# GpSimd's place for the adaptive-weight loads in the recurrent heads: behind the key products, in front of the first updates' middles

## The chip, the cores and the metric

The kernel runs on the eight NeuronCores of one Trainium2 chip, each core on one element of the batch. The cores exchange nothing. A core has five engines with queues of their own: TensorE (PE in the rows, its weight loads PEld), VectorE (DVE), ScalarE (ACT), GpSimd (POOL) and SyncE (SP). Semaphores order them. Loads that cast float32 to bfloat16 are issued by GpSimd, the others by SyncE, and both use the core's 16 DMA engines. The metric is the device time of the slowest core, in microseconds.

## The reference

Two trunk layers work on 2048 latent tokens of width 1024, with a context prefix of 256 tokens. Each is a pre-norm mixer with a shift, a scale and a gate from the conditioning vector c: `adaln(c) = silu(c) @ ada_w + ada_b`, split in three. The first layer runs four differential softmax attention heads beside four bidirectional HGRN2 heads, the second a gated MLP beside short convolutions.

A recurrent head takes q, a value i and two raw gates, one for each direction. With f = lb + (1 - lb) sigmoid(f_raw), the key is k = 1 - f and the log decay g = log f. In chunks of 64 tokens, with G the running sum of g:

```
o     = (q k^T with exp(G_t - G_s), masked) v + (q exp(G)) S
S_new = exp(G_last) S + (k exp(G_last - G))^T v
```

Both directions start from the final states over the context. Their outputs are added, normalised, gated and multiplied by the output weights. The shift, scale and gate of the second layer, and the gate of the first, depend on c alone. They are needed only behind the recurrent heads, and the kernel computes them during these heads.

## The kernel before

Each core goes through six stages: adaptive products of the first layer, projections, attention, recurrent heads (`*_hgrn`), the second layer's MLP part (`*_tail`) and its convolution part with the output (`*_conv`). The change is in the recurrent heads, which lie between about 540 and 860 us.

The four heads are cut into five pairs of blocks each, 20 pairs in all. Pair p of a head holds block p of the forward direction and block (5 - p) mod 5 of the backward one. Block 0 has the 256 context tokens, the other four have 512 each. The work runs in steps. In step s the engines handle gates of pairs s + 1 and s + 2, decays and keys of pair s, and state products of pair s - 1. What an engine does in a step is a tuple of names in `HGRN_STEP`, and `hgrn_order` turns it into the engine's order for all steps; there is no planner. Each engine waits for semaphores where a buffer or a result has to be ready.

The names that matter, by engine:

- TensorE: `O` reads out an output block from Smid and the scores (L854 and L860), `T` transposes the keys of the previous pair (L810), `A` makes its scores (L821), `ada` multiplies a column of silu(c) by a 1024 x 256 piece of `ada_w` (L868), `X` and `Y` make q (L801) or the sums of squares of an output (L879), `U0` and `U1` make the state products of the pair's two groups of chunks (L841), and the f's make the raw gates (L793).
- ScalarE: `M` takes the exponential of the mid values (L957), `X` and `Y` copy q to SBUF (L973), `exp` is the second exponential of the gate (L939), `E` makes the decays that the keys need (L898) and those that q needs (L902). They stand in the order T, M, X, exp, E.
- VectorE: `scan` is the running sum (L1073, two of 512 columns in most steps), `A` masks scores (L1018), `U0` and `U1` update the states Vin (L1038, four chunks and two directions each), `qg` multiplies q by its decay (L1051).
- GpSimd: `sub` subtracts the mid value (L1109), `kg` makes the keys, that is sigma times the decay (L1117), `U0` and `U1` make the middles Smid of a group, one product for each direction (L1135), `load` issues the weights of a later head (L741, only in steps 3 and 8) or of the tail, `ada` issues the adaptive loads (L116), `fin` multiplies an output by its gate (L1123).

Sixteen pieces of `ada_w` are used in pairs, in steps 3, 4, 5, 8, 9, 10, 13 and 14 (`ADA_STEPS`). There are two buffers `wa2`. The first two pieces are loaded after attention. From then on, GpSimd waits in `ada` of a step until TensorE's product of piece n is done, and loads piece n + 2 into the same buffer:

```
elif name "ada" (GpSimd):
    w.wait_ge(s["full%d" % u.bank], u.full)
    load_later(k, a + 2)
elif name "ada" (TensorE):
    w.wait_ge(s["wa2%d" % (a % 2)], 16 * (a // 2 + 1))
```

So pieces loaded in step 3 are used in step 4, those of 4 in 5, 5 in 8, 8 in 9, 9 in 10, 10 in 13 and 13 in 14. In step 14 there is nothing left to load. A piece is 1024 rows of 256 columns, cast on the way, 512 KB as it arrives. A head's weights are 768 KB in one load.

The middles of a group need VectorE's updates of its first three chunks. VectorE's update of the fourth chunk of the next group overwrites a slot of Vin that they read, and waits for them:

```
w.wait_ge(s["Smid%d" % d], 8 * h + max((q - 7) // 4, 0))   # VectorE, L1038
w.wait_ge(s["S%d" % d], 35 * h + 4 * i + 3)                # GpSimd, L1135
```

For the fourth chunk of a step's U1 these are the middles of the same step's U0. TensorE's read-out `O` waits for the middles of its block. The last group of a head has no fourth update, since that state isn't used.

Of the kernel before, what the change touches and what calls it, by code (L numbers as in the profile page):

```python
# [590 lines left out]
def pair_groups(p):  # L591
# [10 lines left out]
    "pool": ("sub", "kg", "U0", "load", "ada", "U1", "fin"),  # L602
}


# [1263 lines left out]
```

## Time and profile before

| | |
|---|---|
| median of 3 runs | 1217.31 us (1216.61 to 1219.17) |
| profiled execution | 1217.24 us |
| its span (core 3, the slowest) | 1216.2 us |
| spans of the eight cores | 1201.8 to 1216.2 us |
| granted TensorE clock, core 3 | 0.918 |
| TensorE matmul busy | 1012.5 us (83%) |
| VectorE / ScalarE / GpSimd busy | 640.9 / 661.7 / 478.7 us |
| chain that ended last, by engine | PE 64%, DMA 9%, DVE 9%, POOL 6%, issue 6%, ACT 5% |
| of it, landing of adaptive weights | 8% of the span |

The busy times are over the whole kernel, whose stages have different limits: attention keeps TensorE at 9 tenths of its time, while the recurrent heads keep it at 4 to 7. The chain is followed back from the last instruction, at each step to what released it. A change in one stage is worth what that stage's waits say. All seven steps with adaptive loads lie between 575 and 760 us.

### The profile page before, as it was taken

To read this page: it belongs to the slowest core of one execution; us is meant where nothing else is said; L and a number is where in the kernel's file an instruction comes from. 1 tells how busy PE (TensorE), PEld (TensorE's weight loads), DVE (VectorE), ACT (ScalarE), POOL (GpSimd) and SP (SyncE) were. 2 spreads that over 40 slices of the span, in tenths; PEclk is the share of its full clock that TensorE was granted. 3 is DMA by queue.
4 is the path that set the end of the run, shared out by engine and by line. 5 is a ranking of instruction groups with operands and counts; after the bars stand their busy time and mean duration, and the time that the engine had idled before them with its cause. 6 is when DMAs were issued, how large, how long until landed. Compare 5 with 4: busy or idle time off the path is not lost.

```text
span 1216.2 us, 21657 instructions; the slowest of 8 cores (1201.8 to 1216.2 us)
## 1 busy us (share of the span) xinstructions
PE 1012.5 (83%) x7453; PEld 530.7 (44%) x7453; DVE 640.9 (53%) x1379; ACT 661.7 (54%) x967; POOL 478.7 (39%) x475
## 2 busy tenths in 40 slices
PE   1589998999999999997457466764599997899998
PEld 0244554565555555444234234333244443344443
DVE  3359886334433443146438438578466665255343
ACT  1046666999999998454339348583244443222200
POOL 2269995111101111113547548475345554122100
PEclk9799999999999999999677676886799998899999
DMA  9971210700010000200450541109733334320167
GB/s 200 167 145 53 70 35 1 122 2 1 2 16 1 2 1 2 35 1 1 61 70 1 77 55 17 38 1 223 228 104 105 104 105 121 70 70 19 70 214 270
DMA packets 44797, 87.64 MB, mean 72 GB/s; under 512 B 4848, under 2 KB 29584, under 8 KB 43536
## 3 DMA queue, kind: packets, MB, share of 16 engines
q0 software_dynamic: 26544, 29.36, 16.5%
q1 hardware_dynamic: 18144, 56.89, 14.8%
q8 instruction: 61, 1.00, 0.3%
q14 instruction: 48, 0.39, 0.1%
HBM read 98.81 MB, written 16.79 MB: 95 GB/s over the span
## 4 chain that ended last, share of the span: by engine, by line
PE 64%; DMA 9%; DVE 9%; issue 6%; POOL 6%; ACT 5%; another core or an unknown queue 0%; DVEq 0%; ACTq 0%; POOLq 0%; SPq 0%
PE psum L464 13%; PE psum L1435 9%; DMA arena<-ada_w 8%; PE psum L428 7%; PE psum L1270 6%; PE psum L1444 5%; PE psum L801 3%; PE psum L773 3%; PE psum L275 2%; PE psum L783 2%; PE psum L793 2%; PE psum L272 2%; PE psum L286 2%; PE psum L280 2%; DVE arena L1374 2%
## 5 line engine op out<-in xcount | busy, mean ns | idle before, releaser
L479 ACT ACTIVATE arena<-psum 128x1024 bf16<-128x1024 f32 x288 | 265.9, 1103 | 7.9 <-PE psum L464 7.9
L464 PE MATMUL psum<-arena 128*128 128x129 bf16 x2304 | 183.0, 221 | 8.2 <-DVE arena L499 6.0
L464 PEld LDWEIGHTS psum<-arena 128*128 128x128 bf16 x2304 | 130.8, 98 | 76.5 <-issue 61.5
L428 PE MATMUL psum<-arena 64*128 64x512 bf16 x576 | 112.1, 387 | 2.8 <-ACT arena L479 1.6
L1038 DVE SCALAR_TENSOR_TENSOR arena<-arena,psum 128x128 f32<-128x128 f32 x272 | 74.5, 340 | 73.4 <-PE psum L841 67.2
L1435 PE MATMUL psum<-arena 128*128 128x512 bf16 x512 | 112.6, 383 | 0.0
L552 POOL TENSOR_TENSOR arena<-arena 128x4 f32<-128x4 f32 x16 | 16.1, 1008 | 216.9 <-DVE arena L521 216.9
L793 PE MATMUL psum<-arena 128*128 128x512 bf16 (+1 forms) x320 | 77.3, 393 | 14.5 <-ACT arena L992 12.0
L1270 PE MATMUL psum<-arena 128*128 128x512 bf16 x384 | 87.6, 385 | 0.0
L1117 POOL TENSOR_TENSOR arena<-arena 128x512 bf16<-128x512 f32 (+1 forms) x40 | 45.7, 1164 | 81.7 <-ACT arena L898 81.7
L1435 PEld LDWEIGHTS psum<-arena 128*128 128x128 bf16 x512 | 50.6, 99 | 61.6 <-issue 2.5
L1135 POOL TENSOR_TENSOR arena<-arena 128x512 bf16<-128x512 f32 x64 | 73.7, 1176 | 9.6 <-DVE arena L1038 9.5
L1243 PE MATMUL psum<-arena 128*128 128x512 bf16 x256 | 60.9, 394 | 8.1 <-POOL arena L1123 8.1
L1073 DVE TENSOR_TENSOR_SCAN arena<-arena 128x512 f32<-128x512 f32 (+1 forms) x40 | 64.5, 1653 | 0.3
L1530 POOL TENSOR_TENSOR arena<-arena 128x512 bf16<-128x512 f32 x16 | 26.1, 1630 | 92.8 <-DVE arena L1502 92.8
L1109 POOL TENSOR_TENSOR arena<-arena 128x256 f32<-128x256 f32 (+3 forms) x40 | 22.4, 580 | 91.3 <-ACT arena L957 91.3
L377 POOL TENSOR_TENSOR arena<-arena 128x1024 bf16<-128x1024 f32 x18 | 42.4, 2355 | 38.3 <-DVE arena L327 38.2
L1270 PEld LDWEIGHTS psum<-arena 128*128 128x128 bf16 x384 | 37.5, 99 | 43.1 <-issue 2.8
L1444 PE MATMUL psum<-arena 128*128 128x512 bf16 x256 | 55.4, 379 | 0.0
L499 DVE COPY arena<-psum 128x390 f32<-128x390 f32 (+1 forms) x48 | 21.9, 512 | 62.8 <-PE psum L464 62.8
L389 POOL TENSOR_TENSOR arena<-arena 128x16 f32<-128x16 f32 (+1 forms) x18 | 49.8, 2768 | 13.0 <-DVE arena L344 12.9
L793 PEld LDWEIGHTS psum<-arena 128*128 128x128 bf16 x320 | 32.0, 106 | 52.4 <-issue 26.1
(182 smaller groups left out, 1835.0 us busy)
## 6 DMA issues: line engine op xcount, KB each, us to landing
arena<-x SPq DMA_DIRECT2D x32, 512.0 KB, 4.6
out<-arena SPq DMA_DIRECT2D x32, 512.0 KB, 4.4
arena<-ada_w POOLq DMA_DIRECT2D x16, 512.0 KB, 7.5
arena<-out SPq DMA_DIRECT2D x16, 512.0 KB, 5.2
arena<-ada_w POOLq DMA_DIRECT2D x4, 1024.0 KB, 31.8
arena<-even_w_A POOLq DMA_DIRECT2D x4, 1024.0 KB, 56.6
arena<-even_w_out SPq DMA_DIRECT2D x8, 512.0 KB, 7.1
arena<-odd_w_D POOLq DMA_DIRECT2D x4, 1024.0 KB, 9.8
```

Of the source, the lines that this page charges most:

```text
L389: pool.tensor_tensor(out=k.qrs[t % 2][:, lo:16], in0=k.qss[t % 2][:, lo:16], in1=k.mh[:, lo:16], op=ALU.pow).then_inc(s["qrs"], 1)
L428: mm = pe.matmul(k.bank(3 + 2 * (g % 2) + m), lhsT=k.qkT[rows, 4 + b // 4, j * 128:(j + 1) * 128], rhs=k.qkT[rows, b // 4, q0:q0 + 512], s ...
L464: mm = pe.matmul(acc_of(k, m, t)[:, 0:129], lhsT=k.Et[g % 3][:, m * 512 + t * 128:m * 512 + (t + 1) * 128], rhs=k.vaug[:, j, b // 4, 0:129 ...
L479: e = act.activation(out=k.Et[g % 3], in_=k.psum[:, 3 + 2 * (g % 2):5 + 2 * (g % 2), :].rearrange("p b n -> p (b n)"), func=AF.Exp)
L793: mm = pe.matmul(k.bank(u.bank)[:, 0:nt], lhsT=k.wB[h % 2][:, 1 + i, c, :], rhs=k.hT[:, c, t0:t0 + nt], start=(c == 0), stop=(c == 7))
L1038: dve.scalar_tensor_tensor(out=k.Vin[d][:, cn % 8, :], in0=k.Vin[d][:, c % 8, :], scalar=m_of(k, a, d, c), in1=pu, op0=ALU.mult, op1=ALU.a ...
L1073: dve.tensor_tensor_scan(out=H, data0=k.smask[:, 0:nt], data1=H, initial=first, op0=ALU.mult, op1=ALU.add).then_inc(s["G"], 1)
L1135: pool.tensor_tensor(out=k.Smid[d][:, c0 - 4:c0, :], in0=k.Vin[d][:, c0 % 8:c0 % 8 + 4, :], in1=m_of(k, a, d, c0, 4).unsqueeze(2).to_broad ...
L1243: mm = pe.matmul(k.bank(u.bank), lhsT=k.yT[:, c, t * 128:(t + 1) * 128], rhs=k.o_wo[c][:, n * 512:(n + 1) * 512], start=(c == 0), stop=(c ...
L1270: mm = pe.matmul(k.bank(u.bank), lhsT=k.h1[:, c, i * 128:(i + 1) * 128], rhs=k.wC[:, g, c, :], start=(c == 0), stop=(c == 7))
L1435: mm = pe.matmul(k.bank(u.bank), lhsT=k.wD[j][:, g, c, :], rhs=k.h1[:, c, b * 512:(b + 1) * 512], start=(c == 0), stop=(c == 7))
L1444: mm = pe.matmul(k.bank(u.bank), lhsT=k.yT[:, c, i * 128:(i + 1) * 128], rhs=k.o_wo[c][:, n * 512:(n + 1) * 512], start=(c == 0), stop=(c ...
```

## The change

GpSimd's order within a step is changed by moving one name. Its `ada`, with its two waits and two DMA issues in steps 3, 4, 5, 8, 9, 10 and 13, goes from behind `load` to behind `kg`. In these steps it now stands in front of the middles of `U0`, and in steps 3 and 8 also in front of the load of a head's weights. The orders of the other engines, the buffers, the semaphores and the sizes stay as they are.

```
--- before.py
+++ after.py
@@ -599,7 +599,7 @@
     "pe": ("O", "T", "A", "ada", "mods", "X", "U0", "Y", "f_ahead", "U1", "f_last", "v"),
     "act": ("f", "ln", "O", "T", "M", "X", "exp", "E", "ada", "mods", "Y", "lf"),
     "dve": ("mods", "scan", "A", "U0", "qg", "U1", "fin", "v", "wo"),
-    "pool": ("sub", "kg", "U0", "load", "ada", "U1", "fin"),
+    "pool": ("sub", "kg", "ada", "U0", "load", "U1", "fin"),
 }
```

## Rows read from the trace of the kernel before

**Rows 1.** Chain of waits, 540 to 870 us, core 3: its shares by line.
```profile
by line: DMA arena<-ada_w 15.3%; issue 14.3%; PE psum L801 8.8%; DMA arena<-even_w_out 6.1%; PE psum L793 5.6%; POOL arena L1135 5.2%; PE psum L773 4.4%; DVE arena L1073 4.2%; DVE arena L1038 3.8%; ACT arena L898 3.5%; ACT arena L939 2.7%; 
```

**Rows 2.** Waits, 540 to 870 us: who <- whom: us in total, times, longest.
```profile
POOL arena L1117 <- ACT arena L898: 80.6, 19, 15.1
...
PE psum L868 <- DMA arena<-ada_w: 46.6, 10, 11.5
...
DVE arena L1038 <- POOL arena L1135: 5.7, 10, 0.6
```

**Rows 3.** What line L868 waited for on core 7: us, times.
```profile
  DMA arena<-ada_w: 40.9, 10
```

**Rows 4.** GpSimd in time order: start, us, line; middles and loads, plain steps.
```profile
606.01 2.04 POOL L1135 TENSOR_TENSOR arena<-arena 128x512 bf16<-128x512 f32 x2
608.00 1.82 POOL L116 DMA_DIRECT2D arena<-ada_w  x2
...
694.53 1.82 POOL L116 DMA_DIRECT2D arena<-ada_w  x2
...
755.23 1.82 POOL L116 DMA_DIRECT2D arena<-ada_w  x2
```

**Rows 5.** TensorE in time order, adaptive products L868; in brackets the idle time before.
```profile
594.79 0.57 PE L868 MATMUL psum<-arena 128*128 128x1 bf16 x16 [11.51 <-DMA arena<-ada_w]
597.44 0.56 PE L868 MATMUL psum<-arena 128*128 128x1 bf16 x16 [2.08 <-DMA arena<-ada_w]
...
618.03 0.56 PE L868 MATMUL psum<-arena 128*128 128x1 bf16 x16 [2.26 <-DMA arena<-ada_w]
...
683.96 0.57 PE L868 MATMUL psum<-arena 128*128 128x1 bf16 x16 [2.09 <-DMA arena<-ada_w]
700.88 0.56 PE L868 MATMUL psum<-arena 128*128 128x1 bf16 x16 [3.89 <-DMA arena<-ada_w]
703.54 0.56 PE L868 MATMUL psum<-arena 128*128 128x1 bf16 x16 [2.10 <-DMA arena<-ada_w]
...
764.01 0.56 PE L868 MATMUL psum<-arena 128*128 128x1 bf16 x16 [2.08 <-DMA arena<-ada_w]
```

**Rows 6.** GpSimd in time order, steps 3 and 8, with the head's weights (L741).
```profile
579.94 2.04 POOL L1135 TENSOR_TENSOR arena<-arena 128x512 bf16<-128x512 f32 x2
581.92 0.63 POOL L741 DMA_DIRECT2D arena<-even_w_B  x1
582.55 1.78 POOL L116 DMA_DIRECT2D arena<-ada_w  x2
...
670.38 1.77 POOL L116 DMA_DIRECT2D arena<-ada_w  x2
```

**Rows 7.** Engines in time order: subtraction of step 4, q products of 4 and 5.
```profile
587.28 1.20 POOL L1109 TENSOR_TENSOR arena<-arena 128x256 f32<-128x256 f32 x2
...
597.87 3.57 PE L801 MATMUL psum<-arena 128*128 128x512 bf16 x8
...
622.29 1.90 PE L801 MATMUL psum<-arena 128*128 128x512 bf16 x8
```

**Rows 8.** Engines in time order: a clean pair of scans, then step 5 to read-out.
```profile
572.52 2.45 DVE L1073 TENSOR_TENSOR_SCAN arena<-arena 128x512 f32<-128x512 f32 x2
...
625.72 2.04 POOL L1135 TENSOR_TENSOR arena<-arena 128x512 bf16<-128x512 f32 x2
...
628.08 4.01 DVE L1073 TENSOR_TENSOR_SCAN arena<-arena 128x512 f32<-128x512 f32 x2
...
629.54 3.38 POOL L1135 TENSOR_TENSOR arena<-arena 128x512 bf16<-128x512 f32 x2
633.06 1.01 PE L860 MATMUL psum<-arena 128*128 128x64 bf16 x16 [4.54 <-POOL arena L1135]
```

**Rows 9.** Spans and granted clock of the cores: the core next to the slowest.
```profile
core 0: 1211.4 us, clock 0.925
```

**Rows 10.** Busy time by stretch: us, PE, PEld, DVE, ACT, POOL, PEclk, DMA share, GB/s.
```profile
583.00:598.00 15.00, 1.41 (x36) 1.09 (x35) 4.66 (x4) 1.16 (x3) 5.47 (x6) 0.50 0.90 122
```

More of the change, by code:

```diff
@@ L601 @@
     "dve": ("mods", "scan", "A", "U0", "qg", "U1", "fin", "v", "wo"),
-    "pool": ("sub", "kg", "U0", "load", "ada", "U1", "fin"),
+    "pool": ("sub", "kg", "ada", "U0", "load", "U1", "fin"),
 }
```

## The prediction

> **What bounds the kernel now.** I read the chain of work that ended last first, for the stretch of the recurrent heads (540 to 870 us). The reader is to see there that no engine leads it: the landing of adaptive weights does, with 15.3% of 330 us, some 50 us [rows 1]. The waits of the same stretch say who stands still for it: TensorE, at the adaptive products of L868, ten times, 46.6 us together and 11.5 at most [rows 2]. The column products wait in two of those ten in each of five steps, and behind them on TensorE's queue stand the step's q products, the first state products (U0) and the next gates, so ScalarE, VectorE and GpSimd run dry as well: GpSimd's own 80.6 us of waiting for ScalarE at the key products L1117 is the echo of it [rows 2]. Every core has the ten waits; the least sum is 40.9 us [rows 3].
>
> Then I read GpSimd's queue in order of time to see where the loads are issued. There are seven steps with a pair of loads (steps 3, 4, 5, 8, 9, 10 and 13). The loads of 3, 4, 8, 9 and 13 are used in the very next step, and these are the five late pairs. Those of steps 5 and 10 are used three steps on, and their products wait for nothing.
>
> **What the change moves.** In each of the seven steps two load issues go in front of two middles (the L1135 pair of U0), and in steps 3 and 8 also in front of the load of a head's weights (L741). Nothing is added or removed. Durations and differences are from one profiled execution of core 3.
>
> *Steps 4, 9 and 13, the plain ones.* The middles start at 606.01 and the loads at 608.00 [rows 4]. The loads move to 606.01: 1.99 us earlier. The semaphores they wait for first are there: TensorE's two products of that step start at 594.79 and 597.44 and take 0.57 us [rows 5]. From the start of the issue to the second product took 618.03 - 608.00 = 10.03 us, in the two other plain steps 703.54 - 694.53 = 9.01 and 764.01 - 755.23 = 8.78 [rows 4, 5]; mean 9.27. TensorE waits 3.89 us for the first and 2.10 for the second of a pair in step 10 [rows 5], which has the least slack of the five; after 1.99 us less it still waits for both. So each gives the full 1.99, three of them 6.0 us. I see nothing that would make this loss of wait partial.
>
> *Steps 3 and 8, with the head's weights in front.* In step 3 the middles start at 579.94, the head's load at 581.92 and the adaptive ones at 582.55 [rows 6]. The move is 2.61 us. The greater part is in the queue: from 582.55 to the second product took 597.44 - 582.55 = 14.89 us against 9.27 in the plain steps, and in step 8 683.96 - 670.38 = 13.58 [rows 5, 6]. The load of 768 KB that was issued just before is what differs, and it will be behind them. Issued at 579.94 the pair is used at 579.94 + 9.27 = 589.2, which is 8.2 us earlier. In step 8 the same pattern stands 87.83 us later (670.38 for 582.55), so the pair goes to 670.38 - 2.61 = 667.77 and is used at 677.04, 6.9 us earlier. Together 15.1. TensorE is ready for the first product at 594.79 - 11.51 = 583.28, well ahead [rows 5]. With the slowest plain step (10.03) the two give 13.6, with the fastest (8.78) 16.1. The head's weights themselves land some 5 us later, for products five steps on.
>
> *What the middles pay.* They start 0.89 + 0.89 us later, say 1.8. VectorE's last update of the second group waits for them already (ten such waits of 5.7 us in all, 0.6 at most [rows 2]), so this update, the next scans and GpSimd's subtraction (587.28 [rows 7]) come up to 1.8 us later, to about 589 and are done by 590.3. What needs the subtraction is ScalarE's second exponential, which stands behind the copy of q in its queue; that copy follows TensorE's first q product (597.87, 3.57 us [rows 7]), which moves to 589.7 and ends at 593.2. Cover of 3 us is left in step 3, and more in the others, where the wait falls by 2 us only. Were the cover gone, it would cost 1.8 us a step. I take zero; the ends are 0 and 5 x 1.8 = 9.0.
>
> *Steps 5 and 10, where nothing is won.* TensorE's read-out of the outputs waits 4.54 us for GpSimd's last middle [rows 8]. Loads, first and second middles follow one another without a gap, so the order alone would change nothing. But two scans of VectorE (628.08, 4.01 us for the pair) fall beside it. Alone, a pair takes 2.45 us; beside them the two middles take 3.38 instead of 2.04 [rows 4, 8]. They take turns. Before, the first scan began beside the load issues, and only one of the middles' two and the second scan were in each other's way, plus the end of the first. Now it begins behind the first of four middles: 625.72 + 1.83 = 627.55 for the issues, then four middles of 1.02 and two scans of 1.2 in turn, 6.5 us, end at 634.05 instead of 632.92. I take 1.0 us per step, 2.0 in all; the ends are -1.2 per step (all middles pass ahead of the scans) and +2.4 (both scans pay as well), that is -2.4 to +4.8.
>
> The Trainium skill, SBUF — State Buffer, section "Who interferes with whom", says that a VectorE instruction with two SBUF inputs contends with a GpSimd one that reads SBUF, and that whichever issued first blocks the other wholly. The trace agrees: 4.01 + 3.38 us beside each other for what takes 2.45 and 2.04. By sharing in proportion the added overlap would cost under half as much; the sum would be 1 us better.
>
> **Sum.** 6.0 + 15.1 - 0 - 2.0 = 19.1 us less. The profiled execution took 1217.24 us, its span 1216.2, with 1.0 around it; 1217.24 - 19.1 = 1198.1. The median of the runs is 0.07 us above, so 1198.2. Behind the last late pair the order is one chain, which only shifts. The slowest core stays slowest: it is 4.8 us ahead of the next [rows 9], and the others have the same waits, of 40.9 us at least [rows 3].
>
> **Rivals.**
> *The queue is not what held the pair in steps 3 and 8.* If the head's load shares the DMA engines with the adaptive ones even when issued behind them, only the issue is won: 3 x 1.99 + 2 x 2.61 - 2.0 = 9.2 us, 1208.1. Against it: the plain pairs arrive one after the other, 2.1 us of wait apart, not together [rows 5]. Chance 0.10.
>
> The Trainium skill, DMA: Bandwidth & Descriptors, section "Queues, rings and completion order", has descriptors consumed in ring order on each DMA engine, with no barrier between them. Its fixed part of about 2 us and 436 GB/s for a DMA from GpSimd (section "Anatomy of one DMA") would put 512 KB at an estimate of 3.2 us; the trace has more than twice that to the first product, so I don't use it.
>
> *The clock comes back.* From 583 to 598 us TensorE is granted 0.50, its lower level of 1.2 GHz, and the first eight q products behind it take 3.57 us, against 1.90 for eight later ones [rows 7, 10]. If shorter waits leave it at 2.4 GHz, each of five saves up to 1.67, 8.3 in all, gain 27.4, 1189.9; in step 10 alone 1.7, 1196.5. For it: step 10 will wait 1.9 and 2.1 us only. Against: with 3.89 and 2.10 us it is still low, and step 3 keeps a wait of 6. Chance 0.12, most of it for one or two steps, at 1195.
>
> *The late middles set the step.* The mechanism is VectorE's last update, which waits for the first group's middles, and behind it scan, ScalarE's exponential of the mid values, subtraction and exponential of the next step. It decides if this chain, and not the landing, releases the key products. Then the earlier landing is worth nothing and the price is 5 x 1.8 + 2 x 1.0 = 11.0 us: 1228.3. For it: VectorE waits for these middles in ten places now. Against it: in step 3 the subtraction is finished by 588.5 and q's copy can't start before 597.87 + 3.57 = 601.4 [rows 7]; the chain would have to be 13 us longer. Chance 0.04.
>
> *The loads don't move.* If GpSimd stood at the new place until TensorE's product of the same step, they would start no earlier: 0 to -2 us, 1217 to 1219. The products end 8 us before 606.01 [rows 4, 5]. Chance 0.04.
>
> **How the numbers follow.** Forecast 0.70 at 1198.2, with its own range of 1194 to 1203 (terms 13.6 to 16.1, -2.4 to +4.8, and a part of the cover lost). With the rivals: 0.10 at 1208, 0.12 at 1195 or below, 0.04 at 1228, 0.04 at 1218. The range of 8 in 10 is 1193.5 to 1208. A measurement of this kernel can tell 0.2% from no change, 2.4 us. Faster 0.93, same 0.03, slower 0.04.
>
> **What would show it.** In the waits, L868 on ada_w falls from 46.6 to about 46.6 - 21 = 25 us, with the longest from 11.5 to near 4. In GpSimd's order of time, two load issues stand directly behind L1117, and L741 behind the first middles. The product pair of step 4 comes 9 to 10 us after its first issue, not 14.9. VectorE waits for L1135 about 1.8 us longer in five steps and nothing on the chain comes of it. TensorE's 4.54 us before L860 become about 5.5. The forecast is wrong if the pair still takes 13 us or more (first rival), if the first q products take 1.9 us (second), or if the key products L1117 are released by the subtraction and not by q's copy (third).

## The result, and the profile after

The changed kernel takes 1200.99 us in the median of four runs (1198.85 to 1202.32), where the kernel before takes 1218.24 (1216.61 to 1222.14). The ratio is 0.9852, its 95% interval 0.9823 to 0.9881, that is 17 us or 1.5% less. Forecast were 1198.2 us and 19.1 us less. Ratios leave out executions that the second, slower state of the chip disturbed; the profiles of `e1_swap` (cores 6 and 7) and `e2_late_head` (cores 2 and 3) are of such executions.

The waits between 540 and 860 us come first, again of core 3 (who <- whom: us in total, times, longest):

```profile
POOL arena L1117 <- ACT arena L898: 54.1, 19, 8.1
...
PE psum L868 <- DMA arena<-ada_w: 27.1, 10, 5.1
...
PE psum L860 <- POOL arena L1135: 14.6, 5, 4.8
...
DVE arena L1038 <- POOL arena L1135: 13.7, 17, 1.7
```

Against [rows 2] the wait for adaptive weights fell from 46.6 to 27.1 us, its longest from 11.5 to 5.1. The wait of GpSimd's key products, its echo, fell by 26.5. VectorE now waits 13.7 us for the middles and not 5.7. That is the price of lateness, and the question is whether it counts.

In order of time, core 3, steps 3 to 5 (start us, us, engine, line; idle time before in brackets):

```profile
580.46 1.84 POOL L116 DMA_DIRECT2D arena<-ada_w  x2
582.30 2.06 POOL L1135 TENSOR_TENSOR arena<-arena 128x512 bf16<-128x512 f32 x2
583.54 0.35 DVE L1038 SCALAR_TENSOR_TENSOR arena<-arena,psum 128x128 f32<-128x128 f32 x1 [1.71 <-POOL arena L1135]
584.28 0.62 POOL L741 DMA_DIRECT2D arena<-even_w_B  x1
...
588.79 1.20 POOL L1109 TENSOR_TENSOR arena<-arena 128x256 f32<-128x256 f32 x2
588.90 0.57 PE L868 MATMUL psum<-arena 128*128 128x1 bf16 x16 [5.08 <-DMA arena<-ada_w]
592.01 0.57 PE L868 MATMUL psum<-arena 128*128 128x1 bf16 x16 [2.55 <-DMA arena<-ada_w]
592.44 3.57 PE L801 MATMUL psum<-arena 128*128 128x512 bf16 x8
...
596.16 0.59 ACT L973 COPY arena<-psum 128x512 f32<-128x512 f32 x1 [7.47 <-PE psum L801]
...
598.12 2.52 POOL L1117 TENSOR_TENSOR arena<-arena 128x512 bf16<-128x512 f32 x2 [8.14 <-ACT arena L898]
...
600.58 1.84 POOL L116 DMA_DIRECT2D arena<-ada_w  x2
...
606.56 0.54 PE L868 MATMUL psum<-arena 128*128 128x1 bf16 x16 [1.74 <-DMA arena<-ada_w]
...
609.24 0.56 PE L868 MATMUL psum<-arena 128*128 128x1 bf16 x16 [2.14 <-DMA arena<-ada_w]
```

The two issues stand in front of the middles, and the head's load (L741) behind them. VectorE's update waits 1.71 us for its middle where 0.6 was the most before. The subtraction of step 4 ends at 590.0, and q's copy starts at 596.16: six microseconds of cover. The plain pair issued at 600.58 is used 8.66 us later. The pair issued at 580.46, with nothing ahead of it in the queue, takes 11.55 us, not 14.89 as in [rows 5, 6], but not 9.27 either.

One profiled execution holds eight cores, so I also took, from each, the time from the start of one step's key products (L1117) to the start of the next step's, and the median of the eight. It stands under the later of the two steps, so 4 is the time from the keys of step 3 to those of step 4. The table has every step in which loads were issued or used, and steps 6 and 11. "Again" is the second profile of the changed kernel, "swap" is `e9_swap_again`, "first" is `e8_first`.

| step | before | changed | again | swap | far back | twice | split | before keys | first | no loads |
|---|---|---|---|---|---|---|---|---|---|---|
| 3 | 14.8 | 14.8 | 14.0 | 14.0 | 14.8 | 14.8 | 14.8 | 15.7 | 15.6 | 14.0 |
| 4 | 25.1 | 20.4 | 19.4 | 23.2 | 18.8 | 18.7 | 20.1 | 15.2 | 12.3 | 12.0 |
| 5 | 19.5 | 17.4 | 17.6 | 20.2 | 17.4 | 17.4 | 10.9 | 11.8 | 11.5 | 10.9 |
| 6 | 15.0 | 15.8 | 15.9 | 16.6 | 17.0 | 15.8 | 14.1 | 14.1 | 14.3 | 14.4 |
| 8 | 12.1 | 12.1 | 12.1 | 12.1 | 12.1 | 12.1 | 12.1 | 13.5 | 13.9 | 12.1 |
| 9 | 24.1 | 17.9 | 18.2 | 21.0 | 18.5 | 17.9 | 18.6 | 15.1 | 12.2 | 11.9 |
| 10 | 19.4 | 17.3 | 17.4 | 19.6 | 17.4 | 17.5 | 11.3 | 11.4 | 11.6 | 10.9 |
| 11 | 16.9 | 15.9 | 15.8 | 16.5 | 16.5 | 15.8 | 14.3 | 13.8 | 14.4 | 13.2 |
| 13 | 12.1 | 12.1 | 12.1 | 12.1 | 12.1 | 12.1 | 12.1 | 13.5 | 14.2 | 12.1 |
| 14 | 19.2 | 17.0 | 17.1 | 19.4 | 17.0 | 17.2 | 17.1 | 14.3 | 12.4 | 11.1 |

The other columns are the experiments. In some steps the cores come in two or three groups: in step 3 four cores take 14.0 us and four 15.7, and 14.8 lies between them. So a difference of 1 us in step 3, 6 or 11 alone says little. From before to changed, the five steps with a late pair lose 4.7, 2.1, 6.2, 2.1 and 2.2 us, 17.3 in all; in the second profile of the changed kernel 5.7, 1.9, 5.9, 2.0 and 2.1, 17.6. That is about the gain of 17.2 us, but the account doesn't close by itself: in the profiled executions the median core's span falls by 14.0 us (1208.8 to 1194.8) and the slowest core's by 16.1, and steps 12, 16 and 17, which hold no such loads, get 2.8 us longer together.

### The profile page after: what moved, and what is told of

Read it like the earlier page. It is cut to its first block, busy times and chain, and to the rows that moved or that the text cites. A ratio compares the mean times of both kernels' runs of the same rounds, so it can differ in the third digit from the quotient of the medians.

```text
span 1200.1 us, 21584 instructions; the slowest of 8 cores (1185.0 to 1200.1 us)
## 1 busy us (share of the span) xinstructions
PE 1006.2 (84%) x7384; PEld 531.7 (44%) x7453; DVE 643.0 (54%) x1379; ACT 661.8 (55%) x967; POOL 479.8 (40%) x475
## 4 chain that ended last, share of the span: by engine, by line
PE 64%; DMA 9%; DVE 8%; issue 6%; ACT 6%; POOL 6%; another core or an unknown queue 0%; DVEq 0%; ACTq 0%; POOLq 0%; SPq 0%
PE psum L464 13%; PE psum L1435 9%; PE psum L428 8%; DMA arena<-ada_w 7%; PE psum L1270 6%; PE psum L1444 5%; PE psum L793 3%; PE psum L773 3%; PE psum L783 2%; PE psum L272 2%; PE psum L275 2%; PE psum L801 2%; PE psum L286 2%; PE psum L280 2%; DVE arena L1374 2%
## 5 line engine op out<-in xcount | busy, mean ns | idle before, releaser
L1435 PE MATMUL psum<-arena 128*128 128x512 bf16 x502 | 112.0, 383 | 0.5
L552 POOL TENSOR_TENSOR arena<-arena 128x4 f32<-128x4 f32 x16 | 16.1, 1009 | 216.9 <-DVE arena L521 216.9
L793 PE MATMUL psum<-arena 128*128 128x512 bf16 (+1 forms) x313 | 77.8, 400 | 15.9 <-ACT arena L992 12.8
L1270 PE MATMUL psum<-arena 128*128 128x512 bf16 x382 | 87.0, 385 | 0.3 <-issue 0.2
L1135 POOL TENSOR_TENSOR arena<-arena 128x512 bf16<-128x512 f32 x64 | 74.1, 1189 | 8.7 <-DVE arena L1038 8.6
L1117 POOL TENSOR_TENSOR arena<-arena 128x512 bf16<-128x512 f32 (+1 forms) x40 | 45.7, 1165 | 57.3 <-ACT arena L898 57.3
L1243 PE MATMUL psum<-arena 128*128 128x512 bf16 x241 | 59.3, 400 | 9.0 <-POOL arena L1123 8.1
L1109 POOL TENSOR_TENSOR arena<-arena 128x256 f32<-128x256 f32 (+3 forms) x40 | 22.5, 583 | 97.8 <-ACT arena L957 97.8
L527 DVE COPY arena<-psum 128x512 bf16<-128x512 bf16 x16 | 6.8, 424 | 90.9 <-PE psum L439 90.9
```

What stands on the lines that cost most here:

```text
L793: mm = pe.matmul(k.bank(u.bank)[:, 0:nt], lhsT=k.wB[h % 2][:, 1 + i, c, :], rhs=k.hT[:, c, t0:t0 + nt], start=(c == 0), stop=(c == 7))
L1135: pool.tensor_tensor(out=k.Smid[d][:, c0 - 4:c0, :], in0=k.Vin[d][:, c0 % 8:c0 % 8 + 4, :], in1=m_of(k, a, d, c0, 4).unsqueeze(2).to_broad ...
L1243: mm = pe.matmul(k.bank(u.bank), lhsT=k.yT[:, c, t * 128:(t + 1) * 128], rhs=k.o_wo[c][:, n * 512:(n + 1) * 512], start=(c == 0), stop=(c ...
L1270: mm = pe.matmul(k.bank(u.bank), lhsT=k.h1[:, c, i * 128:(i + 1) * 128], rhs=k.wC[:, g, c, :], start=(c == 0), stop=(c == 7))
L1435: mm = pe.matmul(k.bank(u.bank), lhsT=k.wD[j][:, g, c, :], rhs=k.h1[:, c, b * 512:(b + 1) * 512], start=(c == 0), stop=(c == 7))
```

## The experiments

**The queue by itself.** The adaptive loads change place with the head's weights only, behind the middles:

```
-    "pool": ("sub", "kg", "U0", "load", "ada", "U1", "fin"),
+    "pool": ("sub", "kg", "U0", "ada", "load", "U1", "fin"),
```

> GpSimd's order is sub, kg, U0, ada, load, U1, fin: the adaptive pair only changes place with the head's weights of steps 3 and 8. My theory: what held the pair in these two steps was mainly the 768 KB ahead of it in the queue. Then the pair of step 3 is used 9 to 12 us after its first issue (14.9 before), step 4 gets about 4 us shorter and step 9 about 4 us, the other steps stay; in all 7 to 10 us faster than before. Rival, that the order in the queue is worth nothing and only the issue of 0.63 us is won: 1.3 us faster.

Of its four runs one can be compared, at 1205.64 us, too few for a ratio. Its profile has steps 4 and 9 at 21.0 and 19.8 us. It was timed once more, next to the changed kernel.

> The kernel of the first run once more (sub, kg, U0, ada, load, U1, fin) for a time: its runs there were disturbed, but its profile has steps 4 and 9 4.1 and 4.3 us shorter than before and nothing else. So 8 us faster than before, 0.9934 of its time. If only the issue of 0.63 us were won, 0.999.

The ratio is 0.994 (0.9918 to 0.9962), 7.3 us less than before. Steps 4 and 9 take 23.2 and 21.0 us against 25.1 and 24.1; the other three with late pairs don't shrink. The profiled execution was the longest of its ten (1220.5 us against 1213.8 in the median), so these steps understate the gain. From its issue, the pair of step 3 takes 12.0 us in the mean of the eight cores where it took 14.0 before, and that of step 8 10.4 where it took 13.1. So order in the queue is worth more than the 1.3 us of two short issues (the interval begins at 4.6), and the rival by which the loads share the DMA engines alike falls.

> The changed kernel itself, beside the swap on the same chip. It should be another 7 to 9 us faster than the swap: 1.99 us for each of the five late pairs from going past the middles (10.0 us), less what slower pairs of steps 3 and 8 take back. Rival, that the price of 1.0 us in steps 5 and 10 is real: 5 to 7 us faster than the swap.

The changed kernel on the same chip: 0.9859 (0.9823 to 0.9894), 17.2 us less than before, 9.9 less than the swap. Moving past the middles was priced at 5 x 1.99 = 10.0. The intervals don't meet, but they are too wide to tell 9.9 from the 5 to 7 us of this run's rival. The steps are clearer: 5, 10 and 14, which the swap leaves alone, are 2.6, 2.2 and 2.3 us shorter than in the swap.

**What holds the pair of steps 3 and 8.** The head's weights go to steps 6 and 11:

```
-            if a in (3, 8):
+            if a in (6, 11):
...
-                load_wB(k, a // 5 + 2)
+                load_wB(k, {6: 2, 11: 3}[a])
```

> The changed kernel, with the head's weights issued in steps 6 and 11 and not in 3 and 8, so that no load of 768 KB stands behind the adaptive pairs. In the changed kernel the pairs of steps 3 and 8 were used 11.6 and 10.6 us after their first issue, where 9.3 was forecast. Theory A, the load behind them slows them: now 8.6 to 9.0 us in both, and 3 to 4 us faster than the changed kernel. Theory B, the delay is of something else in these steps, such as the other cores reading at the same time: still 10.5 to 12 us, and within 1 us of the changed kernel.

The ratio is 0.9843 (0.9824 to 0.9862), no different from the changed kernel's 0.9852. Though no head's load stands behind it, the pair of step 3 takes 8.5 to 12.0 us over the eight cores, 11.2 or more in five of them (8.5 to 11.4 in cores 4 to 7). The mean of the eight is 10.7 us, where the two profiles of the changed kernel have 11.3 and 10.8. Theory A falls: the load behind doesn't do it. What may do it is in the section on the hardware.

**The far loads put back.** The order has `ada` ahead of U0 only in steps 3, 4, 8, 9 and 13, and behind `load` in 5 and 10:

```
+    "pool": ("sub", "kg", "ada_near", "U0", "load", "ada_far", "U1", "fin"),
...
+    elif name in ("ada", "ada_near", "ada_far"):
...
+            if ADA_STEPS[n] == s and (name == "ada" or (name == "ada_far") == (s in (5, 10))):
```

> The changed kernel, with the loads of steps 5 and 10 put back behind the middles of U0; those of 3, 4, 8, 9 and 13 stay ahead. The prediction priced these two at 1.0 us each: then this kernel is 2.0 us faster than the changed one, and the read-out begins 8.3 us behind the start of the key products against 9.3. The trace of the changed kernel speaks for the rival: its middles end 8.17 us behind that start in most cores, against 8.57 before with the scans at the same place; then this kernel is 0.4 to 0.8 us slower, which can't be told by time, but by the start of the read-out behind the key products.

1200.55 us, 0.985 (0.9832 to 0.9867), as the changed kernel. The time alone can't rule out 2 us, which are 0.0016. The traces can. Here core 0 of the changed kernel, step 5, with the scans starting as early as they can:

```profile
613.68 1.41 POOL L1117 TENSOR_TENSOR arena<-arena 128x256 bf16<-128x256 f32 x2 [8.02 <-ACT arena L898]
615.04 1.83 POOL L116 DMA_DIRECT2D arena<-ada_w  x2
616.88 4.97 POOL L1135 TENSOR_TENSOR arena<-arena 128x512 bf16<-128x512 f32 x4
617.41 5.51 DVE L1073 TENSOR_TENSOR_SCAN arena<-arena 128x512 f32<-128x512 f32 x2
...
621.99 1.01 PE L860 MATMUL psum<-arena 128*128 128x64 bf16 x16 [4.13 <-POOL arena L1135]
```

and core 1 of the kernel with the far loads back:

```profile
612.90 1.42 POOL L1117 TENSOR_TENSOR arena<-arena 128x256 bf16<-128x256 f32 x2 [7.11 <-ACT arena L898]
614.27 2.04 POOL L1135 TENSOR_TENSOR arena<-arena 128x512 bf16<-128x512 f32 x2
616.26 1.83 POOL L116 DMA_DIRECT2D arena<-ada_w  x2
616.64 4.01 DVE L1073 TENSOR_TENSOR_SCAN arena<-arena 128x512 f32<-128x512 f32 x2
618.10 3.38 POOL L1135 TENSOR_TENSOR arena<-arena 128x512 bf16<-128x512 f32 x2
621.62 1.01 PE L860 MATMUL psum<-arena 128*128 128x64 bf16 x16 [4.54 <-POOL arena L1135]
```

From the start of the keys to the read-out it is 621.99 - 613.68 = 8.31 us with the loads ahead, 621.62 - 612.90 = 8.72 with them between. Over steps 5 and 10 of all cores the medians are the same two numbers, 8.31 in the changed kernel and 8.72 both here and in the kernel before. The prediction had 1 us more with the loads ahead, and it is 0.4 less. Four middles in a row lose 0.9 us to the scans (4.97 against 4.04 undisturbed), the two behind the loads lose 1.34 (3.38 against 2.04). The scans bear the rest: 5.51 us for a pair that takes 2.45 alone [rows 8].

**Lateness of the middles, doubled.** In the five near steps GpSimd makes the middles of U0 twice:

```
+                if a in (2, 3, 7, 8, 12) and i % 2:
+                    n_twice += 1
+                    pool.tensor_tensor(out=k.Smid[d][...], in0=k.Vin[d][...], ...).then_inc(s["twice"], 1)
+                    w.wait_ge(s["twice"], n_twice)
```

> The changed kernel, where GpSimd makes the middles of U0 twice in steps 3, 4, 8, 9 and 13, the second time behind a semaphore of the first. So they are ready 2.1 to 2.4 us later still, twice what the change did to them (1.8 us). The prediction put their lateness at 0 us, since the landing of the loads covers it. Theory: cover is left, 0 to 2 us slower than the changed kernel in all. Rival: the middles set the next step already, and this adds 5 times 2.2, some 11 us (1212 us).

0.987 (0.9824 to 0.9916) against 0.9852, on another chip. That is 2 us more in the middle, and the interval leaves room for up to 8. The steps show none of it: 18.7, 17.4, 17.9, 17.5 and 17.2 us, where the changed kernel has 20.4, 17.4, 17.9, 17.3 and 17.0. In the trace (core 3, step 3; L1110 and L1140 here are L1109 and L1135 of the other kernels) the cover is seen directly:

```profile
586.89 0.35 DVE L1038 SCALAR_TENSOR_TENSOR arena<-arena,psum 128x128 f32<-128x128 f32 x1 [1.83 <-POOL arena L1140]
...
591.03 0.56 PE L868 MATMUL psum<-arena 128*128 128x1 bf16 x16 [2.64 <-DMA arena<-ada_w]
592.09 1.20 POOL L1110 TENSOR_TENSOR arena<-arena 128x256 f32<-128x256 f32 x2 [2.73 <-ACT arena L957]
594.89 0.58 ACT L973 COPY arena<-psum 128x512 f32<-128x512 f32 x1 [2.56 <-PE psum L801]
```

VectorE's last update comes at 586.89, the subtraction ends at 593.3, and q's copy still starts later, at 594.89. The rival of 11 us falls; of the cover 1.6 us are left.

**No loads at all.** GpSimd's `ada` is dropped, and TensorE waits for the first two pieces only. The second layer's modulation is then wrong, and the kernel only measures a floor.

> The changed kernel without its fourteen adaptive loads of the recurrent heads, and without GpSimd's waits for them; TensorE multiplies with the first two pieces throughout, so the second layer's shift, scale and gate are not those of the reference. It gives the floor of all that these loads cost. Waits for them were 27 us in the changed kernel's slowest cores and 14 issues are 12.7 us of GpSimd. If the landing alone is what these steps wait for, steps 4, 5, 9, 10 and 14 shrink to 11 to 13 us each and the kernel takes 1160 to 1170 us. If TensorE's low clock behind the waits goes with them, up to 1.7 us more in each of the five. The rival, that the key products and not the landing are next in line right away, gives no less than the kernel with the loads ahead of the keys, 1180 us.

1168.53 us, 0.9548 (0.9517 to 0.9579). All that the loads cost the kernel before is 4.5%; the change wins a third of it. The five steps then take 11 to 12 us each. A part of this floor is TensorE's clock and not the wait itself, as the section on the hardware shows.

**Earlier still.** If the landing is what stands in the way, the loads can go where GpSimd stands idle. First in front of the keys:

```
-    "pool": ("sub", "kg", "ada", "U0", "load", "U1", "fin"),
+    "pool": ("sub", "ada", "kg", "U0", "load", "U1", "fin"),
```

> GpSimd's order is sub, ada, kg, U0, load, U1, fin: the loads also go in front of the key products. Here GpSimd stands idle 8 us and more before the key products of steps 4, 5, 9, 10 and 14 anyway. Theory: the loads of steps 4 and 9 start as soon as TensorE's products of the step are done, some 8 us before their place in the changed kernel, and the wait of 4 us in steps 5 and 10 goes wholly; the loads of 3, 8 and 13 start 2 to 3 us earlier. In all 10 to 16 us faster than the changed kernel, 1185 to 1191 us. Rival: the key products of steps 3, 8 and 13 are late by 1.8 us each and everything hangs on them; then the gain is under 5 us.

1181.25 us, 0.968 (0.9652 to 0.9709), more than was expected. Step 5 falls to 11.8 us. Steps 8 and 13, whose keys now stand behind 1.8 us of issues, are 1.4 us longer each, and steps 9 and 14 behind them 2.8 and 2.7 us shorter. To tell what each group of loads gives, those of steps 4, 5, 9 and 10 alone go in front of the keys:

```
+    "pool": ("sub", "ada_early", "kg", "ada_late", "U0", "load", "U1", "fin"),
...
+            if ADA_STEPS[n] == s and (name == "ada" or (name == "ada_early") == (s in (4, 5, 9, 10))):
```

> The loads of steps 4, 5, 9 and 10 in front of the key products, those of steps 3, 8 and 13 behind them as in the changed kernel. It tells where the kernel with all of them in front wins its 20 us. Theory: by the loads of steps 4 and 9, which start 8 us earlier because GpSimd stood idle before the key products, so step 5 and step 10 take 11.5 us; and by the loads of 3, 8 and 13, which start 2.8 us earlier at the price of 1 us in these steps. Then this kernel is about 3 to 5 us slower than with all in front, at 1184 to 1187 us. Rival: putting loads in front of keys in the three steps without idle time costs what it wins; then the two are within 1 us, or this one is faster.

1188.69 us, 0.9719 (0.9693 to 0.9745), by the ratios some 5 us behind the order with all in front. Steps 5 and 10 are as short as with all loads ahead of the keys (10.9 and 11.3), but 4, 9 and 14 stay at 20.1, 18.6 and 17.1 us. So the loads of steps 3, 8 and 13 are worth moving too, though the keys pay: steps 3 and 4 together take 34.9 us here and 30.9 with all ahead, 13 and 14 29.2 and 27.8.

Then in front of the subtraction:

```
+    "pool": ("ada", "sub", "kg", "U0", "load", "U1", "fin"),
```

> GpSimd's order is ada, sub, kg, U0, load, U1, fin: the loads in front of the subtraction as well. In steps 3, 8 and 13 TensorE's products of the step are done 2.5 us before the subtraction starts and GpSimd is idle, so these loads start some 3 to 5 us earlier than behind the subtraction and delay it by nothing. In steps 4, 9, 10 the products wait for their own loads, and the subtraction now waits for them too, which it did not need. Theory: the earlier loads of 3, 8 and 13 win 2 to 4 us each, the later subtraction costs less, since the key products wait for q's copy: 1172 to 1180 us. Rival: the subtraction behind the product of steps 4 and 9 becomes the chain, 1.8 us of issues and 1.2 us of subtraction in series: 1182 to 1190 us.

1177.76 us, 0.9629 (0.9604 to 0.9654). It was run once more:

> The order ada, sub, kg, U0, load, U1, fin once more, on the same chip as the changed kernel: 22 to 26 us faster than it, 0.963 of the time of before, as in its first run. Per step: 12.3 and 12.2 us in steps 4 and 9 and 12.4 in step 14, and 0.8 to 2 us more than the changed kernel in steps 3, 8 and 13, whose key products stand behind the issues.

1177.53 us, 0.9632 (0.9605 to 0.9658), on the same chip as the changed kernel's 0.9859. It is 27 us (2.3%) faster than the changed kernel. By steps the second profile differs from what was expected: 12.8, 12.3 and 11.7 us in steps 4, 9 and 14, and 12.8 and 12.7 in steps 5 and 10, where the first has 11.5 and 11.6. The waits of the first profile, core 3:

```profile
POOL arena L1117 <- ACT arena L898: 28.5, 19, 3.2
...
PE psum L868 <- DMA arena<-ada_w: 1.4, 2, 0.9
```

and the same steps in order of time, core 3:

```profile
578.87 0.98 PE L868 MATMUL psum<-arena 128*128 128x1 bf16 x32
579.72 1.89 PE L801 MATMUL psum<-arena 128*128 128x512 bf16 x8
...
591.09 0.54 PE L868 MATMUL psum<-arena 128*128 128x1 bf16 x16
592.49 0.56 PE L868 MATMUL psum<-arena 128*128 128x1 bf16 x16 [0.85 <-DMA arena<-ada_w]
592.91 3.41 PE L801 MATMUL psum<-arena 128*128 128x512 bf16 x8
```

In step 4 the products of both pieces run without a wait, in step 5 one waits 0.85 us, and the wait of 46.6 us is down to 1.4. Over the eight cores it is 1.4 to 5.8 us, where it was 40.9 to 46.8 before. What the order costs is seen in the table: some 2 us each in steps 8 and 13. In step 3 the cores still take 14.0 or 15.7 us.

## Why the prediction was right, and where it was not

The direction, the mechanism and the range held. Term by term:

- *The landing of the adaptive weights sets these steps.* Right. Each order that made late pairs land earlier shortened the kernel, down to 0.963, and without loads it is 0.955. The far pairs of steps 5 and 10, put back, changed nothing.
- *Three plain steps, 1.99 us each, 6.0 in all.* Right: 2.1, 2.1 and 2.2 us (second profile 1.9, 2.0, 2.1).
- *Steps 3 and 8, 8.2 and 6.9 us.* The mechanism was right, as the swap shows, and the first of the two sizes was off: 4.7 and 6.2 us in one profile, 5.7 and 5.9 in the other, 10.9 to 11.6 where 15.1 was written. The failing step is "issued at 579.94 the pair is used at 579.94 + 9.27". The 9.27 came from pairs of other steps. At this place the pair took 11.55 us in core 3 and 8.6 to 13.3 over the cores, 11.3 in their mean. In cores 4 and 7 it passed the 13 us that I had named as the sign of the first rival; it is the swap that rules this rival out. I took the whole excess over a plain pair for the load ahead; but 2.3 of 5.6 us in step 3 and 1.4 of 4.3 in step 8 stay when that load is behind, and in step 3 much of it stays when it is issued in another step. What makes this rest isn't shown; the traces point to the neighbouring core (below). My lower end for the two, 13.6 us, was too high.
- *Late middles, 0 us of 0 to 9.0.* Right, as far as the steps tell. VectorE waited 1.71 us in place of 0.6, doubling the lateness lengthened none of the steps behind it by more than 0.2 us, and the cover in step 3 was 6 us where I had worked out 3, since the landing stayed later than forecast.
- *Steps 5 and 10, 2.0 us lost.* Wrong. Steps 6 and 11, into which a loss at the read-outs would fall, are together 0.2 us shorter than before, and the read-outs start 0.4 us sooner behind the keys, 8.31 us in the median against 8.72. The failing step is "four middles and two scans in turn, 6.5 us". They are seldom served in turn. Of 32 cases (two steps, eight cores, two profiles of the changed kernel) three went as I had it, with a read-out 9.2 to 9.3 us behind the keys. In 21 the scan starts inside the first middle, three middles pass before it and the four take 4.97 us; in eight it starts later in the row and they take 4.04.
- *The slowest core stays slowest.* Wrong, without weight: in the profiled run core 4 is slowest and core 3, with core 1, 1.2 us behind it.

```profile
core 3: 1198.9 us, clock 0.920
core 4: 1200.1 us, clock 0.923
```

Put with measured terms, 6.4 + 10.9 - 0 + 0.2 = 17.5, against 17.2 measured. Two errors of opposite sign, 4.2 us too much and 2.2 too little, hid behind a forecast that was 2 to 3 us off: that it came so close is in part luck. The 2.8 us that steps 12, 16 and 17 give back stood in no term, and remain unexplained. Of the rivals, the shared queue fell with the swap. The clock that comes back did not happen in this kernel: the first q products behind the wait still take 3.2 to 3.6 us in all five steps of the cores, 3.57 in core 3. The late middles fell. The loads did move.

The larger miss is none of these. GpSimd's idle time before the keys (15.1 us at most [rows 2]) was in the rows, and I read it as an echo only. It was also the room in which the loads could have been issued, worth another 27 us.

## What to carry to other kernels

If a wait ends with a landing, follow the load back to its issue and list what its queue does before it: other loads first (each costs its transfer), then arithmetic whose consumer has cover, then idle time, in which an issue is free. Price a moved load by pairs at the same place on every core, not by pairs elsewhere in one. And the engine that idles because of the late load is the one that can issue it earlier.

## What the runs showed of the hardware

**The later of two neighbouring cores has the slower loads.** In steps 3 and 8 of seven profiles (before, changed twice, swap, far back, twice, split), I compared issue time and the time from issue to second product within cores 0 and 1, 2 and 3, 4 and 5, 6 and 7, leaving out issues less than 0.3 us apart. In 52 of 52 the core that issued later took longer. In all other choices of two cores it is 213 of 307. In the four neighbours left out, both took 11.7 to 13.6 us. In the changed kernel's step 3 the earlier cores of three such pairs take 9.1 us in the mean and the later ones 12.7; cores 0 and 1, issuing together, take 12.1 and 12.6. By step 13 the cores have drifted 13.7 us apart, and all take 8.4 to 8.9. This takes each core's start as common, which the traces don't show, and no run here silenced a neighbour, so the cause is argued and not shown.

The Trainium skill, Trainium Kernel Development and Optimization, section "NeuronCore Architecture", gives the main memory to pairs of NeuronCores. That would fit, but no run here shows that cores 0 and 1, 2 and 3 and so on are such pairs.

**A row of GpSimd's middles mostly keeps a waiting scan out.** In core 0's step 5, in shorter stretches of the changed kernel's trace:

```profile
616.88 2.05 POOL L1135 TENSOR_TENSOR arena<-arena 128x512 bf16<-128x512 f32 x2
617.41 3.60 DVE L1073 TENSOR_TENSOR_SCAN arena<-arena 128x512 f32<-128x512 f32 x1
...
618.88 2.96 POOL L1135 TENSOR_TENSOR arena<-arena 128x512 bf16<-128x512 f32 x2
```

The first scan's record begins at 617.41, inside the first middle. The second middle ends undisturbed (2.05 us for the first two). The scan needs 3.60 us. The other two middles take 2.96, so one scan passes among them and only there. In 21 of the 32 cases it is so. In three the scan begins 4.2 to 4.3 us behind the keys, where the second middle starts, and scans and middles do take turns, as here in core 3, step 10:

```profile
691.14 1.42 POOL L1117 TENSOR_TENSOR arena<-arena 128x256 bf16<-128x256 f32 x2 [6.91 <-ACT arena L898]
694.33 5.93 POOL L1135 TENSOR_TENSOR arena<-arena 128x512 bf16<-128x512 f32 x4
695.42 4.01 DVE L1073 TENSOR_TENSOR_SCAN arena<-arena 128x512 f32<-128x512 f32 x2
700.40 1.01 PE L860 MATMUL psum<-arena 128*128 128x64 bf16 x16 [4.54 <-POOL arena L1135]
```

In eight it begins 4.4 us or more behind them, and all four middles pass first. Why the three differ isn't shown.

The prediction drew on the Trainium skill, SBUF — State Buffer, section "Who interferes with whom", for whoever issued first blocking the other wholly. The blocking is there, 5.51 us for 2.45. But a scan issued ahead of the second and the third middle did not go ahead of them. With load issues between the middles, as before, it did get in. The measurement decides: who issued first does not by itself tell whose turn comes next.

**TensorE's lower clock went with the waits in four steps of five.** In the kernels before and changed, the first eight q products behind the wait take 3.2 to 3.6 us in all five steps of every core whose records are complete. Without any loads, core 3, steps 3 to 5:

```profile
575.37 0.61 PE L841 MATMUL psum<-arena 64*128 64x128 bf16 x8 [3.12 <-DVE arena L1038]
575.91 1.89 PE L793 MATMUL psum<-arena 128*128 128x256 bf16 x8
...
580.09 1.03 PE L868 MATMUL psum<-arena 128*128 128x1 bf16 x32
580.98 3.32 PE L801 MATMUL psum<-arena 128*128 128x512 bf16 x8
...
592.30 0.94 PE L868 MATMUL psum<-arena 128*128 128x1 bf16 x32
593.10 1.89 PE L801 MATMUL psum<-arena 128*128 128x512 bf16 x8
```

The granted clock is in the column ahead of the last two, first for the changed kernel's eight of step 4, then for the two stretches of eight above:

```profile
592.44:596.01 3.57, 3.57 (x16) 1.08 (x15) 0.00 (x0) 0.00 (x0) 0.00 (x0) 0.50 0.45 91
...
580.98:584.30 3.32, 3.32 (x17) 1.08 (x14) 3.32 (x3) 0.23 (x2) 0.63 (x1) 0.56 0.95 189
593.10:594.99 1.89, 1.89 (x16) 0.75 (x14) 1.89 (x3) 0.50 (x2) 0.89 (x3) 1.00 0.03 9
```

In step 4 the eight are slow without a wait for a load, so the wait isn't needed for the lower level of 1.2 GHz: the products before them were slow already (eight of 256 columns in 1.89 us, after an idle 3.12 us in which TensorE waited for VectorE). But in steps 5, 9 and 10 all eight cores run them at the upper level, 2.4 GHz, and in step 14 five do. So of the five times 1.67 us that the second rival priced, the kernel without loads gets back between three and four. The changed kernel, whose waits only became shorter, got back none. The order with all loads first got some back: in steps 5 and 10, five and six of the eight cores begin at the upper level.

**Not settled.** Steps 12, 16 and 17 are 0.6, 1.2 and 1.0 us longer in the changed kernel than before. The kernels with the far loads back and with no loads have the same times there within 0.2 us, so the place of the loads beside these steps doesn't explain it.
